# Attention output with the probabilities stationary and V, widened by a column of ones, streamed

### Which function is being tuned?

```python
proj = x @ w_in                       # 2 x 4096 rows, 2048 features
q_a, k_a, v_a, z_a, u_g, v_g, z_g, q_c, z_c, g_logit = jnp.split(proj, split_at, axis=-1)
# branch A: 8 heads of 128; a block is 256 keys
s_blk = q . mean(k_block), past blocks only; sel = top_k(s_blk, 3)
p = softmax over (the 3 selected blocks, and the query's own block up to the query)
y_a = (p @ v) * silu(z_a)
# branch B: chunked spatial gating; branch C: attention into 256 memory rows
y_g = gelu(u_g) * (w_causal @ layer_norm(gelu(v_g)) + b_s) * silu(z_g)
y_c = softmax(q_c @ mem_k / 16) @ mem_v * silu(z_c)
merged = sum over branches of sigmoid(g_logit) * (y @ w_branch)
out = layer_norm(alpha * x + merged @ w_out)
```

### What does the change do?

PV takes the exponentials of 128 queries as the stationary operand and streams 128 columns of V and one column of ones, so an output tile is 128 queries by 129 columns, whose last column is the sum. Four such tiles belong to a half of a head: three lie in bank 0 (or 1), the fourth in bank 2 (or 3). V is kept 132 columns wide in HBM and SBUF. VectorE inverts the sums and multiplies the tiles by them (`divide`), TensorE transposes the four tiles in F32 into bank 7 (`turn_out`), and VectorE multiplies by the gate (`gate_out`). The matmuls for the sums and the way of the sums through HBM are gone. Score tiles have banks 4, 5 and 6. Bank 7 takes in turn both halves of the next q projection, both transposed outputs, the block scores, and the first half of zg. The projection pieces between the units are spread anew.

```diff
-GROUP_ENDS = (11, 23, 39)
+VW = 132
+def out_place(t):
+    return (2 + t // 4, 0) if t % 4 == 3 else (t // 4, 129 * (t % 4))
+SIDE_0 = {ui: 2 if ui % 2 == 0 and ui < 10 else 1 for ui in range(11)}
+SIDE_1 = {ui: 2 if ui % 2 == 0 and ui < 23 else 1 for ui in range(14, 25)}
+SIDE_2 = {ui: 2 if ui < 38 else 1 for ui in range(31, 40)}
...
-        ALL8, SCORES, SIDE, PAIR = tuple(range(8)), (4, 5, 6, 7), (4, 5, 6, 7, 3), (6, 7)
+        ALL8, SCORES, SIDE, PAIR = tuple(range(8)), (4, 5, 6), (4, 5, 6, 7, 3), (6, 7)
+        BETWEEN = (4, 5, 6, 7)
...
 # the DMA queue of SyncE, per head
-                turn_sums(hd, 0)
...
-                hand_round(hd, 0)
-                turn_sums(hd, 1)
-                if nxt < 8:
-                    store_sel(h, e, nxt)
-                    for g in range(3):
-                        load_mask(nxt, g)
-                hand_round(hd, 1)
-                if nxt < 8:
-                    for g in range(3, 8):
-                        load_mask(nxt, g)
+                load_kt(nxt)
+                load_vh(nxt)
+                store_sel(h, e, nxt)
+                for g in range(8):
+                    load_mask(nxt, g)
...
 # TensorE, pv of one unit
-                    h.matmul(PS[half][:, x0 - base:x1 - base], lhsT=vh_sb[hd % 2][:, k_pos(kg, r), :], rhs=p[:, c:c + x1 - x0], start=first and n == 0, stop=end)
-                if ui in GROUP_ENDS:
-                    sums(hd, GROUP_ENDS.index(ui))
+                    for t in range(x0 // 128, x1 // 128):
+                        b, o = out_place(t)
+                        i = h.matmul(PS[b][:, o:o + 129], lhsT=p[:, c:c + 128], rhs=vh_sb[hd % 2][:, k_pos(kg, r), 0:129],
+                                     start=(ui, n, t) in OUT_FIRST, stop=(ui, n, t) in OUT_LAST)
+                        c += 128
+                i.then_inc(pe_att.handle, pe_att.up("pv", hd, ui))
+            def turn_out(ring, hd, half):
+                e.wait_ge(l_identf)
+                e.wait_ge(dve_fin, hd, half, "o")
+                e.wait_ge(dve_fin, hd, half, "o3")
+                b = banks.take(e, ring, ("oT", hd, half), (dve_fin, hd, half, "y"))
+                for t in range(4):
+                    i = h.transpose(out=PS[b][:, t * 128:(t + 1) * 128], in_=otok[half][:, t, :], identity=identf)
+                i.then_inc(pe_att.handle, pe_att.up("oT", hd, half))
...
 # TensorE, one head
                 for ui in range(NU):
                     score(hd, ui)
-                    if ui < 4:
-                        proj((3,), *early, 0, range(4 * ui, 4 * ui + 4))
-                    elif 6 <= ui < 22:
-                        proj((3,), *early, 1, range(ui - 6, ui - 5))
-                    elif ui == 27 and nxt < 8:
-                        block_scores((3,), nxt)
+                    spread((7,), *early, 0, SIDE_0, ui)
+                    spread((7,), *early, 1, SIDE_1, ui)
+                    spread((7,), *late, 0, SIDE_2, ui)
+                    if ui == 28 and nxt < 8:
+                        block_scores((7,), nxt)
                     if ui >= LAG:
                         pv(hd, ui - LAG)
+                    if ui == 12 and hd >= 1:
+                        turn_out((7,), hd - 1, 1)
+                    if ui == 26:
+                        turn_out((7,), hd, 0)
                 for n in range(LAG):
-                    proj(SCORES, *late, 0, range(4 * n, 4 * n + 4))
+                    proj(SCORES, *late, 1, range(4 * n, 4 * n + 4))
                     pv(hd, NU - LAG + n)
-                proj(SCORES, *late, 1)
...
 # ScalarE, one head
-                    if ui == 3 and nxt < 8:
+                    if ui == 10 and nxt < 8:
                         q_in(nxt)
...
 # VectorE, a half of a head
+            def divide(hd, half):
+                h.reciprocal(out=rsum[:, half, 3:4], in_=PS[2 + half][:, 128:129]).then_inc(dve_fin.handle, up("r3"))
+                h.tensor_scalar(out=otok[half][:, 3, :], in0=PS[2 + half][:, 0:128], scalar1=rsum[:, half, 3:4], scalar2=None, op0=ALU.mult).then_inc(
+                    dve_fin.handle, up("o3"))
+                h.reciprocal(out=rsum[:, half, 0:3], in_=PS[half][:, 128:387:129]).then_inc(dve_fin.handle, up("r"))
+                h.tensor_tensor(out=otok[half][:, 0:3, :], in0=PS[half][:, 0:387].rearrange("p (t d) -> p t d", t=3)[:, :, 0:128],
+                                in1=rsum[:, half, 0:3].unsqueeze(2).broadcast_to([128, 3, 128]), op=ALU.mult).then_inc(dve_fin.handle, up("o"))
+            def gate_out(hd, half):
+                h.tensor_tensor(out=Y[:, hd, cs], in0=PS[banks.of("oT", hd, half)][:, :], in1=sz[hd % 2][:, cs], op=ALU.mult).then_inc(
+                    dve_fin.handle, dve_fin.up(hd, half, "y"))
...
                 for ui in range(NU):
                     seen(hd, ui)
-                    if ui == LAST[0] + LAG:
-                        take_sums(hd, 0)
-                    if ui == 22 and nxt < 8:
+                    if ui == 12 and hd >= 1:
+                        gate_out(hd - 1, 1)
+                    if ui == 17:
+                        divide(hd, 0)
+                    if ui == 25 and nxt < 8:
                         q_in(nxt)
-                    if ui == 10 and hd >= 1:
-                        finish(hd - 1, 1)
+                    if ui == 27:
+                        gate_out(hd, 0)
                     if nxt < 8:
-                        if ui == 36:
+                        if ui == 29:
                             past_scores(nxt)
```

More of the change, by code:

```diff
@@ L101, with out_steps @@
 LAG = 4
-GROUP_ENDS = (11, 23, 39)
-def group_of(ui):
-    return sum(ui > end for end in GROUP_ENDS)
+VW = 132
+def out_place(t):
+    return (2 + t // 4, 0) if t % 4 == 3 else (t // 4, 129 * (t % 4))
+def out_steps():
+    first, last = {}, {}
+    for ui, (half, _, parts) in enumerate(UNITS):
+        for n, (_, x0, x1) in enumerate(parts):
+            for t in range(x0 // 128, x1 // 128):
+                first.setdefault((half, out_place(t)[0]), (ui, n, t))
+                last[half, out_place(t)[0]] = (ui, n, t)
+    return set(first.values()), set(last.values())
+OUT_FIRST, OUT_LAST = out_steps()
+SIDE_0 = {ui: 2 if ui % 2 == 0 and ui < 10 else 1 for ui in range(11)}
+SIDE_1 = {ui: 2 if ui % 2 == 0 and ui < 23 else 1 for ui in range(14, 25)}
+SIDE_2 = {ui: 2 if ui < 38 else 1 for ui in range(31, 40)}
 WARM = 48
@@ L143, in build @@
     kT_d = nc.dram_tensor("kT_scr", [8, 128, 4096], BF16).ap()
[L144 removed]
+    v_d = nc.dram_tensor("v_scr", [8, 128, 32, VW], BF16).ap()
     sel_d = nc.dram_tensor("sel_scr", [8, 128, 128], BF16).ap()
[L146 to L147 removed]
     with ExitStack() as st:
@@ L160, in build @@
         R_Y = sbt("R_Y", [128, 24 * KB], BF16)
-        R_MG = sbt("R_MG", [128, 16 * KB], BF16)
+        R_MG = sbt("R_MG", [128, 8 * KB + 2 * 32 * VW], BF16)
         R_P = sbt("R_P", [128, 42 * KB], BF16)
@@ L170, in build @@
         kmt = sbt("kmt", [128, 8, 16], F32)
-        dq = sbt("dq", [32, 2, 4, 16], F32)
-        rq = sbt("rq", [32, 2, 2, 16], F32)
+        rsum = sbt("rsum", [128, 2, 4], F32)
         kmb = sbt("kmb", [128, 8, 16], BF16)
@@ L192, in build @@
         wk_sb = [wk_at(hd) for hd in range(8)]
-        wB = R_MG[:, :].rearrange("p (h k n) -> p h k n", h=2, k=16)
-        merged = R_MG[:, :].rearrange("p (c t) -> p c t", c=16)
+        wB = R_MG[:, 0:16 * KB].rearrange("p (h k n) -> p h k n", h=2, k=16)
+        merged = R_MG[:, 0:16 * KB].rearrange("p (c t) -> p c t", c=16)
         ws = [P(60 + 4 * i, 2048).rearrange("p (k n) -> p k n", k=16) for i in range(4)]
@@ L202, in build @@
         kso = [P(32 + 2 * i, 1024) for i in range(4)]
-        vso = P(40, 8192).rearrange("p (h t d) -> p h t d", h=8, t=8)
+        vso = P(40, 64 * VW).rearrange("p (h t d) -> p h t d", h=8, t=8)
         xc = [P(12 * i, 6144).rearrange("p (k t) -> p k t", k=16) for i in range(2)]
         kst = [P(32 + 6 * i, 3072).rearrange("p (h t) -> p h t", h=8) for i in range(2)]
-        vst = [P(44 + 6 * i, 3072).rearrange("p (h t d) -> p h t d", h=8, t=3) for i in range(2)]
+        vst = [P(44 + 6.1875 * i, 24 * VW).rearrange("p (h t d) -> p h t d", h=8, t=3) for i in range(2)]
         memT = P(24, 4096).rearrange("p (k m) -> p k m", k=16)
@@ L213, in build @@
         mvt = [otmp[:, 128 * i:128 * i + 128].bitcast(BF16) for i in range(2)]
-        pT = [P(kb, 512) for kb in (*range(28, 40), *range(18, 22))]
+        pT = [P(kb, 512) for kb in (*range(28, 40), *range(18, 21))]
+        identf = P(21, 128, F32)
         NP = len(pT)
@@ L222, in build @@
         mtmp = P(50, 512, F32)
-        dsb = [P(52 + 2 * i, 512, F32) for i in range(2)]
-        qT = [P(56 + 2 * i, 1024) for i in range(2)]
+        otok = [P(52 + 2 * i, 512, F32).rearrange("p (t d) -> p t d", t=4) for i in range(2)]
+        qT = [P(58 - 2 * i, 1024) for i in range(2)]
         kt_sb = [R_MG[:, i * 4096:(i + 1) * 4096] for i in range(2)]
```

(100 more changed lines are left out.)

32 lines of the change are left out of this document (9 added, 23 removed).

### What does the profiler show before the change?

The page is one execution under the profiler, slowest core; times in us unless marked ns, Lnnn a source line. Parts: engine busy times, 40 slices in busy tenths (PEclk is TensorE's granted clock), DMA queues, the critical chain, the costliest instruction groups (busy, mean ns, idle before and its releaser), DMA issues.

```text
span 1687.4 us, 24023 instructions; the slowest of 8 cores (1669.1 to 1687.4 us)
## 1 busy us (share of the span) xinstructions
PE 1653.4 (98%) x8696; PEld 803.6 (48%) x8696; DVE 634.4 (38%) x1202; ACT 399.7 (24%) x692; POOL 114.9 (7%) x221
## 2 busy tenths in 40 slices
PE   8999999999999999999989999999999999999997
PEld 4444555555555444444444444444444444444443
DVE  3872112111112455555545435421221311312587
ACT  2210100010001555556645422411011011011000
POOL 3100000000000000000000010011110111100000
PEclk9999999999999999999999999999999999999999
DMA  9987255444464786656766362447466474542831
GB/s 139 181 163 135 70 100 97 85 90 86 90 124 101 149 151 143 131 143 163 168 108 149 74 107 43 76 75 125 76 100 105 76 131 71 79 76 44 256 150 75
DMA packets 80722, 190.08 MB, mean 113 GB/s; under 512 B 12704, under 2 KB 42016, under 8 KB 74720
## 3 DMA queue, kind: packets, MB, share of 16 engines
q0 software_dynamic: 31248, 110.18, 40.7%
q1 hardware_dynamic: 49360, 78.36, 16.1%
HBM read 273.09 MB, written 25.59 MB: 177 GB/s over the span
## 4 chain that ended last, share of the span: by engine, by line
PE 85%; DMA 10%; DVE 1%; issue 1%; SPq 1%; ACT 1%; POOL 0%; DVEq 0%; ACTq 0%; POOLq 0%
PE ps L584 32%; PE ps L784 10%; PE ps L639 10%; PE ps L624 9%; PE ps L794 7%; DMA rec_scr<-rq 4%; PE ps L568 3%; PE ps L560 3%; PE ps L679 3%; PE ps L664 2%; DMA R_P<-sel_scr 2%; PE ps L632 2%; PE ps L550 1%; PE ps L542 1%; DMA R_P<-wmv 1%; DMA sel_scr<-R_P 1%
## 5 line engine op out<-in xcount | busy, mean ns | idle before, releaser
L584 PE MATMUL ps<-R_XT,R_P 128*128 128x512 bf16 x3072 | 705.0, 379 | 1.6 <-DVE R_P L1214 0.9
L584 PEld LDWEIGHTS ps<-R_XT,R_P 128*128 128x128 bf16 x3072 | 298.0, 98 | 347.6 <-issue 7.1
L784 PE MATMUL ps<-R_Y,R_P 128*128 128x512 bf16 x768 | 168.4, 379 | 0.0
L639 PE MATMUL ps<-R_MG,R_P 128*128 128x512 bf16 x768 | 168.1, 379 | 0.0
L901 ACT ACTIVATE R_P<-ps 128x512 bf16<-128x512 f32 (+2 forms) x320 | 158.7, 566 | 39.1 <-PE ps L664 34.4
L624 PE MATMUL ps<-R_P,R_Y 128*128 128x384 bf16 x1024 | 167.7, 326 | 0.0
L936 ACT ACTIVATE R_P<-ps 128x512 f32<-128x512 f32 x96 | 57.3, 597 | 418.2 <-PE ps L584 418.2
L1285 DVE TENSOR_TENSOR rden<-ps,R_P 128x512 f32<-128x512 f32 x32 | 22.1, 692 | 320.1 <-PE ps L784 320.1
L1178 DVE TENSOR_TENSOR R_P<-R_P 128x512 bf16<-128x512 bf16 (+2 forms) x336 | 115.7, 372 | 46.5 <-ACT R_P L901 39.0
L624 PEld LDWEIGHTS ps<-R_P,R_Y 128*128 128x128 bf16 x1024 | 100.2, 98 | 67.1
L679 PE MATMUL ps<-R_P,R_MG 128*128 128x512 bf16 (+3 forms) x432 | 115.8, 312 | 14.5 <-DVE R_P L1178 14.4
(11 more groups left out here) (124 smaller groups left out, 1113.4 us busy)
## 6 DMA issues: line engine op xcount, KB each, us to landing
R_P<-wA POOLq DMA_DIRECT2D x96, 512.0 KB, 6.1
R_P<-xc POOLq DMA_DIRECT2D x8, 1536.0 KB, 14.6
R_P<-wbr POOLq DMA_DIRECT2D x48, 256.0 KB, 5.1
R_MG<-kT_scr SPq DMA_DIRECT2D x8, 1024.0 KB, 6.4
R_MG<-v_scr SPq DMA_DIRECT2D x8, 1024.0 KB, 9.5
kT_scr<-R_P SPq DMA_DIRECT2D x8, 768.0 KB, 4.2
v_scr<-R_P SPq DMA_DIRECT2D x16, 384.0 KB, 3.7
R_Y<-wA POOLq DMA_DIRECT2D x8, 512.0 KB, 18.0
```

What stands on the lines that cost most here:

```text
L584: i = h.matmul(PS[bank_of[name]][:, :], lhsT=ws[sl][:, kc, :], rhs=xT[:, kc, half * 512:(half + 1) * 512], start=kc == 0, stop=kc == 15)
L639: i = h.matmul(PS[b][:, :], lhsT=xc[g % 2][:, kc, t * 128:(t + 1) * 128], rhs=wB[:, half, kc, :], start=kc == 0, stop=kc == 15)
L784: i = h.matmul(PS[b][:, :], lhsT=wbr_sb[fc % 2][br][:, kc, :], rhs=Y[:, br * 8 + kc, half * 512:(half + 1) * 512], start=kc == 0, stop=kc ...
```

### How long did it take before?

| | |
|---|---|
| time, median of 3 runs | 1686.99 us (1686.75 to 1690.35) |
| the profiled execution, its own time | 1688.96 us |
| its span on the slowest core (core 1) | 1687.4 us |
| spans of the eight cores | 1669.1 to 1687.4 us |
| TensorE matmul busy | 1653.4 us, 98% |
| VectorE busy | 634.4 us, 38% |
| ScalarE busy | 399.7 us, 24% |
| granted TensorE clock, mean | 0.993 of full |

### What did the forecast say?

In the heads TensorE is nearly always busy, so its work and waits set the time. Adding 7 us a head against 4.4 saved was put at 2.4 lost net, 19 over eight heads: 1705 us, range 1676 to 1722.

### What happened to the run time?

The kernel now needs 1.8% more time.

The changed kernel takes 1718.97 us (median of 4 runs), against 1688.67 us for the kernel before on the same chip. The ratio is 1.0175, with a 95% interval of 1.0156 to 1.0194: slower by about 30 us. In some runs of every kernel (1 of the 4 here) the cores of one half of the chip showed a lower granted clock and the time was longer; the ratios leave these out, and of the run without transposes one was left, of the one with the full start alone two, whose times are given without a ratio. Beside the first four experiments the kernel before took 1692.68 us, and beside the fifth, on another chip, 1691.98 us; each ratio is to the kernel before as measured beside it.

A forecast was written before the change was run, and what follows sets the result against it.

The forecast's parts named there:

- The main cause: In the heads: whoever takes bank 7 after VectorE's unit u waits about 2.4 us from the score of u.
- The price of each hand-over: Bank 7 waits per head: 1.4 us at unit 14 (transposes included), 1.5 at 26, 1.8 at 28, 0.9 at 31.
- the 0.3 to 0.9 allowed: At unit 26 of a head: the transposes add 0.3 to 0.9 us to the bank 7 wait.
- The savings: Per head: matmuls for the sums 2.6 us and waits for a mask 1.8 us go, together 4.4 us.
- PV itself: PV in the heads keeps its price: four matmuls of 128 columns, 55 ns apiece, cost what one of 512 did.
- the start of a head: Less projection work covers the ScalarE work there, and three score banks add about 1 us.
- The balance of the heads: Per head, costs against savings: 2.4 us lost net, or 19 us over eight heads.
- the forecast's own terms, 7 less 4.4: Per head: 7 us added by bank 7 waits, transposes and the head's start, against 4.4 us saved.
- The way to the other side: Bank 7 hand-overs hide behind units; 35 us go, about 15 come, 1667 us; faster by over 0.2% had chance 0.24.

The follow-up runs named there:

- full start: Changed kernel with the first half of the q projection in a head's first four units, four matmuls each, not spread over units 0 to 10: 1719.07 and 1721.91 us.
- the first four experiments: Changed kernel with VectorE's bank 7 reads earlier (1689.61 us), without transposes (1687.52), with full start (1719.07, 1721.91); kernel before with three score banks (1696.25).
- the fifth: Changed kernel with both VectorE's earlier reads of bank 7 and the full start: 1683.30 us, 0.9948 of the kernel before.

### Why was the prediction right in direction and short in size?

**The main cause, as forecast.** The kernel became 30 us slower because bank 7 of PSUM passes from one user to the next within one to three units, and TensorE then waits until VectorE has worked through the masks of later units and read the bank. TensorE waited 30.5 us in all for whoever had to read bank 7, 28.9 of them for VectorE. With nothing changed but the place of VectorE's reads in its program, two or three units earlier, the kernel took 1689.6 us, 0.9978 of the kernel before, these waits were 6.4 us, and six heads took 293.1 us in place of 318.8. That is shown, not argued: the transposes, the PV with stationary probabilities and the three score banks were all still in it. With the transposes left out instead, the time was 1687.5 us (one run).

**The price of each hand-over** was worked out from a latency of 1.7 us from a score to its mask and 0.69 us for a read. Forecast were 1.5 us at unit 26, 1.8 at 28, 0.9 at 31, and 1.4 at 14 with the transposes in it. The trace has idle times of 1.30, 1.5 to 1.7 and 0.73 us (the last in four of seven heads; in one more it was 0.95, and in the two in which the clock had just fallen there was none). It counts idle from the modelled end of the last matmul, 0.38 us after its start, while the next could have started after 0.22, so each is 0.16 us longer: 1.5, 1.7 to 1.9 and 0.9. These three terms held, in part by luck in the last, which is not paid in every head. At units 12 and 14 the waits are 0.26 and 0.79 us, with 0.16 added to each and 0.46 for the transposes 1.8 us, where 1.4 was said. The transposes take 0.46 us, inside the 0.3 to 0.9 allowed.

**The savings** were right in kind. The runs of matmuls for the sums are gone, and so is every wait for a mask: those masks had queued behind the sums' way back. The forecast put the matmuls for the sums at 2.6 us a head; the trace has them busy for 16.8 us in six heads, 2.8 each, tails included. The 14.4 us of mask waits were the slowest core's and fell into six heads, 2.4 each and not 1.8; other cores of the kernel before had waited only 2.7 (core 5) and 4.5 us (core 0). In two of its heads, those with the mask waits of 3.0 and 6.7 us, that core had also lost 6.8 us to the clock. This was not counted; half of it came back, for the slowest core of the changed kernel lost 3.4 us.

**PV itself** kept its price, as forecast from matmuls of 128 columns with new weights each that started 55 ns apart: four of 129 columns take 0.22 us, and one of 512 took 0.22 us.

**What was too small in the heads.** The forecast put "about 1 us" on the start of a head. In the three heads in which a score tile meets a bank that ScalarE has still to read, 0.84 and 0.60 us idle were measured, with 0.16 added to each 1.8 us; in the last four it is about 1.2 (0.18 and 0.67 in the last three). The mean over the six heads measured is 1.5. A further 0.6 us a head, in front of or behind the transpose of the selection, was in no term. There too TensorE meets a bank that ScalarE has still to read, and the program says which: score tiles take banks 4, 5 and 6 in turn, the stretch between two heads takes 4, 5, 6 and 7 in turn with a count of its own, so the second ring can ask for the very bank that the first has just filled. Worked through for all seven changes of head, the two counts meet in the first five (banks 5, 4, 6, 5 and 4) and not in the last two, and the trace has a wait of 0.55 or 0.61 us in exactly those five. The kernel before had one ring for both. With three score banks alone put into the kernel before, and the same two rings, the time rose by some 3.5 us.

**The balance of the heads.** The six middle heads cost 15.8 us more on the slowest cores (318.8 against 303.0), 2.6 a head, where 2.4 was said (the forecast's own terms, 7 less 4.4, give 2.6). That closeness is partly luck. By the waits of these six heads, each with its 0.16, the price was 1.5 (unit 26) + 1.7 (28) + 0.6 (31) + 1.8 (12 and 14) + 0.5 (transposes at 26) + 1.5 (start) + 0.6 (change of head) = 8.2 us a head and not 7; saved were 2.6 (sums, as forecast) + 2.4 (mask waits) + 0.6 (clock) = 5.6 and not 4.4: both sides were too small by the same 1.2. It also rests on which core is compared: in the mean of the eight cores the six heads cost 24.1 us more (319.1 against 295.0), 4.0 a head, because most cores of the kernel before had waited less for masks.

**What was too small outside them.** The forecast was 19 us and the spans of the two slowest cores differ by 30.9; 15 of these lie before and behind the six heads. Before the first head it is 6.1 us, which the forecast put at nothing: 4.4 of them are longer waits for a weight load in the K and V stage (0.5 before, 4.9 after) and 1.1 for others ahead of it (5.2 and 6.3). No run here explains them. In the mean of the cores this stage is only 1.5 us longer. The first head took 2.6 us more. Behind the six heads it is 6.3 us, where the last head was expected to cost 2.4: its copy of the next branch's q, which now stands behind the division, is waited for 2.2 us, in place of 0.9, and about 2 us were found in no wait.

**The way to the other side** was that VectorE and ScalarE keep ahead of TensorE, so that the hand-overs of the bank hide behind the units and the kernel takes 1667 us. It did not happen in the order as written. It happened once the order was changed: the 1689.6 us above lies between that case and the forecast.

### What carries over to other kernels?

When a buffer gets a faster turn-over of users, price each hand-over by the program order of the engine that empties it: the latency of the piece of work it stands behind, plus the read, minus what the waiting engine can do in between. Then place the read by what the waiting engine needs first, and not by the moment at which it fills the buffer. Here TensorE multiplies a unit by V four units after its score, so the masks in front of the read were not needed yet: with the read behind the mask of unit 22 for a bank filled at unit 24, and not behind that of unit 25, and the others moved alike, 29 to 33 us were gained. Give two rings that share banks one count, or work through where they meet; that it would have saved the waits of 0.6 us was not tried. And a gain found beside long waits may not show in the time until the waits are gone: beside them the full start of a head gave nothing, as the clock fell more often, and without them 5 to 6 us.

### What did the hardware show?

- The granted clock of TensorE fell from 1.00 to 0.50 behind two stalls close together, 1.3 and 1.5 to 1.7 us idle with 0.9 us of work between them, and stayed there for 3 to 7 us of full work; each fall cost 1.7 or 3.4 us. In the changed kernel that hit two heads of the slowest core and two to four of the others, with the full start seven on the slowest and three to six on the others, with the same stalls. With the early reads no head but the last had a fall on any core. What tips one head and not the next was not tried. The Trainium skill, TensorE: Matmul & The Clock Gate, Part 1, says that the gate knows two settings only, half and full; the slices of 1 us here agree, with 0.50 or 1.00 and values between only at the edges of a fall.
- Stationary operands changed at every matmul of 129 columns cost nothing here: four such matmuls take 0.22 us in the timeline, as one of 512 columns does, and the weight loads of the 1,152 in the kernel are recorded with 99 ns each beside them.
- Four transposes of 128x128 in F32 take 0.46 us, 115 ns each; eight bf16 matmuls of the same size took 0.44 us in the kernel before.
- VectorE's read of a whole bank (128x512 F32) takes 0.68 us and stands in order behind the masks of 0.42 us. The Trainium skill, PSUM — Partial Sum Buffer, "Engine vs sequencer instructions", says that VectorE's queue is strictly first in, first out. The trace agrees: the bank was full at 650.06 us and read at 651.58, behind the mask of a later unit.
